# Rotary positions and the split of query and key rows made once, in the projection stream

### What does this kernel compute?

```python
def apply_rope(x, cos, sin):
    x1, x2 = jnp.split(x, 2, axis=-1)
    rot = jnp.concatenate([-x2, x1], axis=-1)
    return (x * cos[None, :, None, :] + rot * sin[None, :, None, :]).astype(x.dtype)

def second_block(...):
    ...
        h = xn @ w_in[l]
        (a_qkv, a_z, a_ab, b_q, b_k, b_v, c_q, c_k, c_v,
         d_q, d_k, d_v, d_if, d_o) = jnp.split(h, offsets, axis=-1)
        y_a = gdn_mixer(a_qkv, a_z, a_ab, ...)
        y_b = diff_mixer(b_q, b_k, b_v, ..., cos, sin)
        y_c = swa_mixer(c_q, c_k, c_v, swa_sink[l], cos, sin)
        y_d = mlstm_mixer(d_q, d_k, d_v, d_if, d_o, ...)
        ...
        x = x + jnp.sum(gate * branch, axis=2) @ w_out[l]
        xn = rmsnorm(x, norm2_g[l])
        x = x + jnp.square(jax.nn.relu(xn @ w_mlp1[l])) @ w_mlp2[l]
```

### What does the change do?

The columns of the projection are regrouped into tiles of one form each: raw, split, or rope. For a rope tile of 128 rows (two heads), TensorE turns the drained row in the midst of the next unit's products, VectorE makes the sine product, the cosine product and the sum, ScalarE the scaled high part and VectorE the low part; both parts are stored (z_hi and z). The split tiles (Fox and Mlstm queries and keys) go through the last two steps only. Mixers load high and low parts straight into their operand tiles and wait for the loads. The class Rotation is gone, as are GpSimd's cosine products, and the `share` of the mixers is set anew. The rotary tables stay loaded during the projection, the tables of the gated-delta mixer are placed otherwise to make room, and two narrow columns (a_ab, d_if) share one tile, as do ff and ngl. Shortened to its core:

```diff
+TILES1, C1, LAST1 = tiles(S1, (("split", -ROOT8, [("fq", 256)]), ("split", 1.0, [("fk", 256)]), ("raw", 1.0, [("fv", 256)]),
+                               ("raw", 1.0, [("ff", 4), ("ngl", 24)]), ("raw", 1.0, [("fg", 256)]), ("raw", 1.0, [("glu", 512)]),
+                               ("raw", 1.0, [("cg", 256)]), ("raw", 1.0, [("nkc", 128)]), ("raw", 1.0, [("nvc", 128)]),
+                               ("rope", ROOT8, [("nq", 512)]), ("rope", 1.0, [("nks", 128)]), ("rope", 1.0, [("nkw", 128)]),
+                               ("raw", 1.0, [("nvs", 128)]), ("raw", 1.0, [("nvw", 128)]), ("raw", 1.0, [("ng", 512)])))
+TILES2, C2, LAST2 = tiles(S2, (("raw", 1.0, [("a_qkv", 1536)]), ("raw", 1.0, [("a_z", 512)]), ("raw", 1.0, [("a_ab", 16), ("d_if", 16)]),
+                               ("rope", ROOT8, [("b_q", 512)]), ("rope", 1.0, [("b_k", 512)]), ("raw", 1.0, [("b_v", 512)]),
+                               ("rope", ROOT8, [("c_q", 512)]), ("rope", 1.0, [("c_k", 128)]), ("raw", 1.0, [("c_v", 128)]),
+                               ("split", 1.0, [("d_q", 256)]), ("split", ROOT8, [("d_k", 256)]), ("raw", 1.0, [("d_v", 512)]),
+                               ("raw", 1.0, [("d_o", 512)])))
...
+    def init_forms(self, z, z_hi, tables):
...
+        self.form = [tiles[e][0] if kind == "z" else None for kind, _, e in self.units]
+        self.roped = {i: n for n, i in enumerate(i for i, f in enumerate(self.form) if f == "rope")}
+        self.final = {i: n for n, i in enumerate(i for i, f in enumerate(self.form) if f in ("rope", "split"))}
...
+    def part_free(self, eng, i):
+        n = self.final[i]
+        if n >= 2:
+            eng.wait_ge(*self.hi_out[n % 2](n // 2 - 1))
+        return n % 2
+
+    def turn_pe(self, i):
+
+        if self.is_form(i, "rope"):
+            self.t.wait_ge(*self.raw_made(i))
+            if not self.roped[i]:
+                self.t.wait_ge(*self.tables_in(0))
+            self.t.matmul(self.bank_of(i)[:, :], self.k.tab(self.rope_tables[0]), self.rows[i % 3][:, :], start=True, stop=True).then_inc(self.turned.sem, 1)
+
+    def rotate_dve(self, i):
+        if self.is_form(i, "rope"):
+            n, row, part = self.roped[i], self.rows[i % 3][:, :], self.part[self.final[i] % 2][:, :]
+            self.part_free(self.v, i)
+            self.v.wait_ge(*self.turned(n))
+            self.v.tensor_tensor(part, self.bank_of(i)[:, :], self.k.tab(self.rope_tables[2]), ALU.mult).then_inc(self.sined.sem, 1)
+            self.v.tensor_tensor(row, row, self.k.tab(self.rope_tables[1]), ALU.mult).then_inc(self.cosined.sem, 1)
+            self.v.wait_ge(*self.sined(n))
+            self.v.wait_ge(*self.cosined(n))
+            self.v.tensor_tensor(row, row, part, ALU.add).then_inc(self.rotated.sem, 1)
+
+    def row_high(self, i):
+
+        if self.is_form(i, "rope", "split"):
+            if self.form[i] == "rope":
+                self.a.wait_ge(*self.rotated(self.roped[i]))
+            else:
+                self.a.wait_ge(*self.raw_made(i))
+            s = self.part_free(self.a, i)
+            self.a.activation(self.part_R[s][:, :], self.rows[i % 3][:, :], ACT.Copy, scale=self.scale(i)).then_inc(self.x_hi.sem, 1)
+
+    def row_lo(self, i):
+        if self.is_form(i, "rope", "split"):
+            self.v.wait_ge(*self.x_hi(self.final[i]))
+            self.v.scalar_tensor_tensor(self.rows_low[i % 3][:, :], self.rows[i % 3][:, :], self.scale(i), self.part_R[self.final[i] % 2][:, :].bitcast(F32),
+                                        ALU.mult, ALU.subtract).then_inc(self.x_lo.sem, 1)
+
+    def store_row(self, i):
+
+        if 0 <= i < self.kept:
+            e, n = self.units[i][2], self.width(i)
+            if i in self.final:
+                s = self.final[i] % 2
+                self.s.wait_ge(*self.x_lo(self.final[i]))
+                self.s.dma_start(self.z_hi[e * P:e * P + n, :], self.part_R[s][0:n, :].bitcast(F32)).then_inc(self.hi_out[s].sem, 16)
+                low = self.rows_low[i % 3][0:n, :].bitcast(F32)
+            else:
+                self.s.wait_ge(*self.raw_made(i))
+                low = self.rows[i % 3][0:n, :]
+            self.s.dma_start(self.z[e * P:e * P + n, :], low).then_inc(self.row_out[i % 3].sem, 16)
...
+    def bank_free(self, i):
+
+        return self.sined(self.roped[i]) if self.is_form(i, "rope") else self.drained(i)
...
             elif i >= 2:
-                self.t.wait_ge(*self.drained(i - 2))
+                self.t.wait_ge(*self.bank_free(i - 2))
             for j in range(depth):
+                if j == 4:
+                    self.turn_pe(i - 1)
                 if i == 0:
...
                 self.split_high(i + 1)
+                if self.is_form(i - 2, "rope"):
+                    self.row_high(i - 2)
+                if self.is_form(i - 1, "split"):
+                    self.row_high(i - 1)
...
-                yield
+                if self.is_form(i - 2, "rope"):
+                    self.row_lo(i - 2)
+                if self.is_form(i - 1, "split"):
+                    self.row_lo(i - 1)
+                yield
+                self.rotate_dve(i - 1)
                 yield
...
-class Rotation:
-
-
-
-
-    def init_rotation(self, items, ring, tables):
-        self.items, self.ring, self.rope_tables = items, ring, tables
-        self.rtmp = [self.sb(f"rope_tmp{i}", [P, T]) for i in range(ring)]
-        self.rotated, self.sined, self.cosined, self.roped, self.high, self.made = [
-            self.sig(n, 2, items) for n in ("rotated", "sin_part", "cos_part", "roped", "x_high", "x_made")]
-
-    turn_share = None
-
-    def rotate_pe(self, p):
-        rot = self.k.tab(self.rope_tables[0])
-        share = self.share if self.turn_share is None else self.turn_share
-        for i in range(self.items):
-            n = p * self.items + i
-            self.t.wait_ge(*self.row_in(p, i))
-            if n >= self.ring:
-                self.t.wait_ge(*self.sined.nth(n - self.ring))
-            self.t.matmul(self.bank[n % self.ring][:, :], rot, self.place(i)[0][:, :], start=True, stop=True).then_inc(self.rotated.sem, 1)
-            yield share
-        yield share
-        yield share
-
...
-    def rotate_dve(self, p):
-        sin = self.k.tab(self.rope_tables[2])
-        for i in range(self.items + 2):
-            if i < self.items:
-                n = p * self.items + i
-                self.v.wait_ge(*self.rotated(p, i))
-                if n >= self.ring:
-                    self.v.wait_ge(*self.roped.nth(n - self.ring))
-                self.v.tensor_tensor(self.rtmp[n % self.ring][:, :], self.bank[n % self.ring][:, :], sin, ALU.mult).then_inc(self.sined.sem, 1)
-            if 0 <= i - 1 < self.items:
-                n, x = p * self.items + i - 1, self.place(i - 1)[0][:, :]
-                self.v.wait_ge(*self.sined(p, i - 1))
-                self.v.wait_ge(*self.cosined(p, i - 1))
-                self.v.tensor_tensor(x, x, self.rtmp[n % self.ring][:, :], ALU.add).then_inc(self.roped.sem, 1)
-            if i >= 2:
-                x, low, high, scale = self.place(i - 2)
-                self.v.wait_ge(*self.high(p, i - 2))
-                if scale is None:
-                    self.v.tensor_tensor(low[:, :], x[:, :], high[:, :].bitcast(F32), ALU.subtract).then_inc(self.made.sem, 1)
-                else:
-                    self.v.scalar_tensor_tensor(high[HD:P, :], x[HD:P, :], scale, high[HD:P, :].bitcast(F32),
-                                                ALU.mult, ALU.subtract).then_inc(self.made.sem, 1)
-            yield
...
+class Nsa(Attention):
     coefs = True
-    score_banks, other_banks, share = 3, ((3, 4), (5, 5)), 0.06
-    turn_share = 0.6
+    score_banks, other_banks, share = 3, ((3, 4), (5, 5)), 0.14
 
...
+    def unit_ready(self, eng, n):
+        if n % 32 == 0:
+            eng.wait_ge(*self.q_in(n // 32))
+        if n < 32 and n % 16 == 0:
+            eng.wait_ge(*self.k_in[n // 16](0))
...
                 self.t.wait_ge(*self.y_stored(g - 1, 1))
-            yield from self.rotate_pe(g)
             self.t.wait_ge(*self.v_in(g))
...
-class Diff(Attention, Rotation, NormedHeads):
+class Diff(Attention, NormedHeads):
     maps, mixes = 2, True
-    score_banks, other_banks, share = 3, ((3, 4), (5, 5)), 0.85
+    score_banks, other_banks, share = 3, ((3, 4), (5, 5)), 1.5
 
...
+    def fetch_q(self, p):
+        at = C2["b_q"] + p * 256
+        for half, src in enumerate((self.k.z2_hi, self.k.z2)):
+            self.s.dma_start(self.qs[half * HD:(half + 1) * HD, 4 * p:4 * p + 4, :].bitcast(F32), heads(src[at:at + 256, :])).then_inc(self.q_in.sem, 16)
+
+    def fetch_k(self, head):
+        at, to = C2["b_k"] + head * P, head % 3 * 2
+        for x, src in ((self.kh, self.k.z2_hi), (self.kl, self.k.z2)):
+            for half in range(2):
+                self.s.dma_start(x[half * HD:(half + 1) * HD, to:to + 2, :].bitcast(F32), heads(src[at:at + P, :])).then_inc(self.k_in.sem, 16)
+
...
```

(75 more changed lines are left out.)

446 lines of the change are left out of this document (206 added, 240 removed).

### What did one profiled run look like?

The page is one execution under the profiler, slowest core; times in us unless marked ns, Lnnn a source line. Parts: engine busy times, 40 slices in busy tenths (PEclk is TensorE's granted clock), DMA queues, the critical chain, the costliest instruction groups (busy, mean ns, idle before and its releaser), DMA issues. The chain is left out here.

```text
span 4007.6 us, 48567 instructions
## 1 busy us (share of the span) xinstructions
PE 3492.7 (87%) x17656; PEld 2880.9 (72%) x17656; DVE 2168.3 (54%) x4168; ACT 1482.5 (37%) x2863; POOL 505.1 (13%) x398
## 2 busy tenths in 40 slices
PE   7888888878798999888879999889999789789998
PEld 6766667656586888666767888668888567577886
DVE  3565644656525766577655333336765676663333
ACT  2313333123424444343434322325543344344332
POOL 0000000000001222111011111002222110112110
PEclk9988889888899999899989999889999899899999
DMA  4621135411144221222223333343222322423332
GB/s 131 180 77 31 32 84 175 99 49 32 32 138 140 72 76 54 81 65 82 83 71 106 95 95 99 93 136 101 76 69 69 92 60 57 109 85 90 100 95 84
DMA packets 554596, 350.09 MB, mean 87 GB/s; under 512 B 73428, under 2 KB 497364, under 8 KB 554092
## 3 DMA queue, kind: packets, MB, share of 16 engines
q1 hardware_dynamic: 554348, 346.84, 30.5%
HBM read 301.36 MB, written 45.42 MB: 87 GB/s over the span
## 5 line engine op out<-in xcount | busy, mean ns | idle before, releaser
L631 PE MATMUL bank<-h,w_hi 128*128 128x512 f32 x2240 | 953.7, 426 | 175.0 <-DVE w_low L624 123.4
L632 PE MATMUL bank<-h,w_hi 128*128 128x512 f32 x2240 | 902.0, 403 | 0.0
L633 PE MATMUL bank<-h,w_low 128*128 128x512 f32 x2240 | 900.7, 402 | 0.0
L618 ACT CAST w_hi<-w 128x1024 fp32r<-128x1024 f32 (+2 forms) x456 | 432.9, 951 | 676.3 <-DMA w<-in_w_mlp 391.0
L624 DVE TENSOR_TENSOR w_low<-w,w_hi 128x1024 fp32r<-128x1024 f32 (+2 forms) x456 | 521.8, 1144 | 241.0 <-ACT w_hi L618 236.1
L631 PEld LDWEIGHTS bank<-h,w_hi 128*128 128x128 f32 x2240 | 436.1, 195 | 294.3 <-DVE w_low L624 164.5
L633 PEld LDWEIGHTS bank<-h,w_low 128*128 128x128 f32 x2240 | 434.9, 194 | 100.5
L632 PEld LDWEIGHTS bank<-h,w_hi 128*128 128x128 f32 x2240 | 437.5, 195 | 90.4 <-issue 9.7
L632 PE MATMUL bank<-yT_low,w_hi 128*128 128x512 f32 x768 | 311.9, 406 | 0.0
L1251 ACT ACTIVATE prob<-bank,softmax_stat 128x512 f32<-128x512 f32 (+3 forms) x256 | 145.0, 567 | 247.1 <-DVE softmax_stat L1285 182.1
L631 PE MATMUL bank<-yT_low,w_hi 128*128 128x512 f32 x384 | 166.3, 433 | 56.6 <-DVE xT L766 43.1
(11 more groups left out here) (426 smaller groups left out, 6032.6 us busy)
## 6 DMA issues: line engine op xcount, KB each, us to landing
w<-in_w_in SPq DMA_DIRECT2D x148, 512.0 KB, 4.2
w<-in_w_mlp SPq DMA_DIRECT2D x128, 512.0 KB, 4.0
z<-z_tile SPq DMA_DIRECT2D x164, 256.0 KB, 4.3
w<-in_w_gate SPq DMA_DIRECT2D x64, 512.0 KB, 4.2
q_twice<-z SPq DMA_DIRECT2D x128, 128.0 KB, 2.9
w<-in_w_branch SPq DMA_DIRECT2D x64, 256.0 KB, 2.9
k_twice<-z SPq DMA_DIRECT2D x88, 128.0 KB, 3.6
w<-in_w_out SPq DMA_DIRECT2D x32, 256.0 KB, 2.8
```

The lines of the kernel that those rows point to most:

```text
L618: self.a.copy(self.wh[s][:, 0:d, 0:n], self.w[s][:, 0:d, 0:n]).then_inc(self.w_high.sem, 1)
L631: self.t.matmul(bank[0:n, :], wh, high, start=j == 0, stop=False)
L632: self.t.matmul(bank[0:n, :], wh, low, start=False, stop=False)
L633: return self.t.matmul(bank[0:n, :], wl, high, start=False, stop=j == self.depth(i) - 1)
```

### How long did it take before?

| what | before |
|---|---|
| median time | 4007.28 us |
| span of the profiled execution | 4007.6 us |
| TensorE matmul busy | 3492.7 us (87%) |
| VectorE busy | 2168.3 us (54%) |
| ScalarE busy | 1482.5 us (37%) |
| GpSimd busy | 505.1 us (13%) |
| TensorE waiting for a low weight part, line 631 | 131.5 us |

### Did it help?

The kernel needs nearly the same time, 0.39% less.

The changed kernel takes 3999.01 us (median of 11 runs) against 4016.2 us of the kernel before in the same rounds: a ratio of 0.9961, 95% interval 0.9948 to 0.9975, or some 16 us faster. The forecast was 3910 us with a range of 3835 to 3985 us; the time lies above it.

What follows compares the result with a forecast made beforehand. The prediction took TensorE's instruction order as the bound (busy 87% of the span, waiting inside rotation phases). 109 + 39 - 60 = 88 us less, about 97 us with a higher clock, gave 3910 us, range 3835 to 3985 us.

Steps and rivals of the forecast that it cites:

- 109 us of TensorE's idle time: Twelve rotation phases removed: 4 x 14.8 us, 4 x 7.6 us and, for sliding-window, an estimated 4 x 5 us given back.
- halving the rotations 39 us of products: Tiles of 128 rows replace two doubled heads: 76 rotations become 38, each two records of about 0.51 us; 39 us less TensorE.
- a half-sentence on the softmax chain: Some freed idle time comes back where output units, no longer hidden behind rotations, meet the softmax chain; no size given.
- some 60 us of waits: Rotations inside the projection, whose partner stages load VectorE most: new waits of 15 us a stage, four stages.
- the gated-delta stretch: VectorE busy 266 of 400 us, TensorE 380; 13 rotated tiles a layer each add four VectorE operations of about 0.7 us.
- The strongest way to the other side: TensorE stalls some 5 us at turned tiles in loaded stages, 190 us in all; kernel about 4050 us; slower 0.09.
- 88 us by the prediction: Whole-kernel sum before the clock's gain: 109 + 39 - 60 = 88 us less.
- Fewer gaps raise the clock a little: Higher TensorE clock from fewer gaps adds a little to the 88 us saved, making about 97 us.

Runs made afterwards that it cites:

- the smaller burst: Changed kernel with value rows first, plus Nsa and Diff operand loads not needed by the first scores issued later: 3912.53 us, 0.9737 of the kernel before.

### Why was the prediction wrong?

The main cause of the outcome: the idle time in the rotation phases belonged for the larger part to the head of each pass, where operands and weight tiles are still landing, and not to the rotation. The change took the phases away and put a larger burst of loads at the same place, so TensorE stands there for value rows, 101.9 us in all where it was 16.3 us. Its idle time in the whole span is 519 us after 515. With the value rows issued first and the operands that aren't needed at once issued later, same bytes and same arithmetic, the changed kernel took 3912.5 us, 0.9737 of the kernel before, instead of 0.9961: 90 us stood at that place.

Point by point:

- *Taking the rotation phases away gives back 109 us of TensorE's idle time, and halving the rotations 39 us of products.* This is the step that failed, in its first term. It put all the idle time of the phases down to the rotation and its VectorE work, and left what would come back as a half-sentence on the softmax chain, without a number. In the six stages of the rotary mixers the idle time fell by 26 us, and elsewhere it rose by 30. With the kernel before run without any rotation but with its phases in place, TensorE's idle time fell by 47 us; in the first phase of the sparse-attention mixer 9.0 of 10.2 us of waits for residual additions stayed, which the prediction had laid to the rotation, and ScalarE stood 12 us for a weight tile as it did before. The loads were in view: in the windows of the kernel before the DMA share is 0.21 and 0.41 in these phases, and the diff shows that a pass's loads grow from pieces of 128 KB to pieces of 256 and 512 KB and that the sparse-attention mixer asks for both passes' queries and keys at once, 4 MB ahead of the value rows where 1.5 MB stood.
- *Inside the projection the rotation costs the other half of the products, 39 us, and some 60 us of waits.* The waits were mis-sized. With the rotation left out of the changed kernel's projection it ran at 0.9877 instead of 0.9961, 34 us for products, VectorE's work and waits together; TensorE's busy time fell by 41 us and its idle time by 3. The prediction feared the gated-delta stretch, where VectorE is now busy for three quarters of the time (269 of 360 us); the waits for the sine product are 4.6 us there, of 24.9 us in all. TensorE has half a unit of other products between the drain and the turn, which may be why. The strongest way to the other side that was named, 5 us at each of the 38 turned tiles, didn't happen.
- The two errors point opposite ways and nearly cancel. The kernel before without its rotation took 138 us less, where the prediction's own terms, 109 us of idle time and 76 rotations of 1.01 us, make some 186; the rotation in the projection costs 34 us, where they make 99. The difference, which is what moving the rotation is worth by itself, is 104 us by the runs and 88 us by the prediction. What was missing beside it was a term for the loads.
- *Fewer gaps raise the clock a little.* Wrong in sign at the heads: in the first one the mean granted clock fell from 0.79 to 0.61. Over a whole run it stayed at 0.92 to 0.93.
- Not thought of: four table columns more in the resident tables moved the weight tiles by 32 bytes. In the kernel before, such a shift alone cost 0.89%, 36 us, by 128x512 products at a distance of 233.3 instead of 226.7 ns at the full clock. The changed kernel has the same 233.3 ns and its weight tiles at the same addresses. Padding its table to a multiple of 64 bytes didn't bring 226.7 back, so for the changed kernel this part stays a likely cause, not a shown one.

The account, with the parts measured in different kernels and so not strictly to be added: 138 us less for the rotation in its phases, 34 us more for rotation in the projection, 90 us more at the heads of passes, and, if the placement is counted, 36 us more. That is 22 us slower, against 16 us faster as measured. The 38 us between were not isolated; VectorE's and ScalarE's halved splits, the shorter program at each pass and overlaps between the parts are candidates. The 90 us are not the rotary mixers' alone: some 36 us of them came by the order of the loads in the Mlstm stages, whose passes lost a splitting phase and not a rotation, and 54 us by the smaller burst in the sparse-attention and differential stages.

The forecast of 3910 us and the 3912.5 us with the loads reordered and put off agree by chance: the waits forecast for the projection stand in for the idle time that was never the rotation's, and the placement's cost, if it is one, is in the measured time and not in the forecast.

### What carries over to other kernels?

A phase that is taken away may be what covered the loads for the next one. Idle time inside a phase is not the phase's own until a run without its work shows it: here 47 of the 109 us went with the work. Ask of each phase that a change removes what was landing in it, and put the loads of the new head of the pass in order of first use, with those that are needed later behind a signal of progress, since weights of a stream next to it queue behind the whole burst. When a change moves a table or a buffer, compare the distance between products in a stretch whose code is the same in both: here it was the look that showed costs that have nothing to do with the idea of the change.

### What did the runs show of the hardware that was not expected?

- Sixteen bytes of added table moved the weight tiles by 32 bytes, from byte 120448 to 120480, and made the kernel before 36 us slower, by 2.9% longer distances between 128x512 products (226.7 to 233.3 ns) with the granted clock at 1.00 in both. A start at 120512 gave 233.3 ns as well, in the changed kernel, and in the kernel before the products that multiply `hidden` (at byte 163584) have 233.3 ns beside the 226.7 ns of those that multiply `h` (at 32896), with the same weight tiles.
- Stream work put at a spot to cover a load can lengthen the wait: 4 to 6 pieces more at the heads of passes cost 57 us, with waits of up to 22.5 us for weight parts and 18.6 us for residual additions.
- ScalarE carried a DMA wait over to an unrelated consumer: 24.4 us for a weight tile became 17.6 us of TensorE waiting for the tanh of a gate that TensorE had handed over at 323.3 us, 18 us before.
